# Expert passes of a two-layer diffusion block: TensorE's gate and up halves as one loop body, eight weight slots, the light pass third

### Which function is being tuned?

```python
def moe_swiglu(h, router, w1, w3, w2):
    ...
    logits = (t @ router).astype(jnp.float32)
    top_val, top_idx = lax.top_k(logits, TOP_K)
    gates = jax.nn.softmax(top_val, axis=-1)
    ...
    def one_block(args):
        xi, e = args
        return (jax.nn.silu(xi @ w1[e]) * (xi @ w3[e])) @ w2[e]
```

### What does the change do?

1. **Gate and up share a body.** The gate half takes the up half's order (`k` = 0 to 5 for both `s`, then 6 and 7 for `s` = 0, then for `s` = 1), and outside pass 0 both halves are one loop over `z` with two turns (`half_pass`). For this a unit `u` of gate and unit `u` + 8 of up must lie in the same slot, so every pass but 0 goes round eight slots (`FIRST` = 1). The waits take `z` into account; `m_silu` starts at 6, so that the first turn's wait for it is met.
2. **Four wide passes as one loop.** The light pass in the middle becomes pass 2 (`MID` = 2). TensorE's code is pass 0 (light, written out), pass 1 (wide), pass 2 (light), a loop over `n` for passes 3 to 6 (wide), pass 7 (light). SP loads passes 1 to 6 in its loop.
3. **The gather moves** behind the up half, into banks 0 and 1 (after the first two of DVE's products, `m_mul`), and the wait for `m_stage` ahead of the down matrix goes; the next pass's first gate matmul waits for it instead.

```diff
-MID = 4
+MID = 2
-FIRST = NE - 2
+FIRST = 1
+HALF = KT - 2 + PASSES * GT
 def used(u):
-    if u < KT:
-        return u + 1 if u < KT - 1 else 2 * KT - 3
     if u < 2 * KT:
-        return 2 * KT - 3 + (u - KT + 1 if u < 2 * KT - 2 else 2 * KT - 6 if u == 2 * KT - 2 else 2 * KT - 4)
-    return u + 2 * KT - 6
+        z, k = u // KT, u % KT
+        return z * HALF + (k + 1 if k < KT - 2 else HALF - 2 if k == KT - 2 else HALF)
+    return 2 * HALF + u - 2 * KT + 1
...
             item_load(0, True)
             sp.wait_ge(items_rd, 3)
-            for n in range(1, FIRST):
-                item_load(n, True)
...
+            act.sem_inc(m_silu, NH)
...
-                    act.activation(stage[:, 0:512], ps[6][:, :], ACT.Copy)
-                    act.activation(stage[:, 512:768], ps[7][:, 0:256], ACT.Copy).then_inc(m_stage, 1)
+                    act.activation(stage[:, 0:512], ps[0][:, :], ACT.Copy)
+                    act.activation(stage[:, 512:768], ps[1][:, 0:256], ACT.Copy).then_inc(m_stage, 1)
...
-            def gather_next(n, straight):
-                pe.wait_ge(m_ya, n + 1)
-                pe.wait_ge(m_yb, n + 1)
-                if straight and n == 0:
-                    pe.wait_ge(tok_rd, 2)
+            def gather_next(n, groups):
+                pe.wait_ge(m_mul, n * NH + (NH + 2))
                 pe.wait_ge(m_sel, n * 3 + 4)
-                for t in range(LIGHT // 32 if straight and n + 1 == MID else GT):
+                for t in range(groups):
...
-                        if k == 0:
-                            pe.wait_ge((m_mul, m_silu)[z], n * NH + (b + 1))
+                        if k == 0 and straight:
+                            pe.wait_ge((m_mul, m_silu)[z], n * NH + (z * NH + b + 1))
+                        elif k == 0:
+                            pe.wait_ge(m_mul, n * NH + (b + 1))
+                            pe.wait_ge(m_silu, z * NH + (n * NH + (b + 1)))
+                            if b == 0:
+                                pe.wait_ge(m_stage, n)
+                                pe.wait_ge(m_x, n * 2 + 2)
...
-                pe.wait_ge(m_x, 1 if straight and n == 0 else n * 2 + 2)
-                for k in range(KT):
-                    columns(0, k, 0, True)
-                    ins = columns(0, k, 1, False)
-                    if k < KT - 1:
-                        ins.then_inc(m_use, 1)
-                for k in range(KT - 2):
-                    columns(1, k, 0, True)
-                    columns(1, k, 1, False).then_inc(m_use, 1)
-                    if k == 1 and not last:
-                        gather_next(n, straight)
-                for s in range(PASSES):
-                    for k in (KT - 2, KT - 1):
-                        columns(1, k, s, s == 0)
-                if last:
-                    pe.wait_ge(m_ya, n + 1)
-                    pe.wait_ge(m_yb, n + 1)
+                def half_pass(z):
+                    for k in range(KT - 2):
+                        columns(z, k, 0, True)
+                        columns(z, k, 1, False).then_inc(m_use, 1)
+                    for s in range(PASSES):
+                        for k in (KT - 2, KT - 1):
+                            columns(z, k, s, s == 0)
+                if straight:
+                    pe.wait_ge(m_x, 1)
+                    for z in range(2):
+                        half_pass(z)
                 else:
-                    pe.wait_ge(m_stage, n + 1)
+                    with pe.Fori(0, 2) as z:
+                        half_pass(z)
+                if not last:
+                    if straight and n == 0:
+                        pe.wait_ge(tok_rd, 2)
+                    gather_next(n, next_groups)
+                pe.wait_ge(m_ya, n + 1)
+                pe.wait_ge(m_yb, n + 1)
...
-            for n in range(FIRST):
-                item_pe(n, True, n in (0, MID))
+            item_pe(0, True, True)
+            item_pe(1, False, next_groups=LIGHT // 32)
+            item_pe(MID, False, True)
...
-            with pe.Fori(FIRST, last_n) as n:
+            with pe.Fori(MID + 1, last_n) as n:
                 item_pe(n, False)
             item_pe(last_n, False, True, True)
```

More of the change, by code:

```diff
@@ L77 @@
 assert MU % NARROW == 0 and PASSES * FB * P == D_FFE and PASSES * FB * D == KT * UNIT
+HALF = KT - 2 + PASSES * GT
 def used(u):
-    if u < KT:
-        return u + 1 if u < KT - 1 else 2 * KT - 3
     if u < 2 * KT:
-        return 2 * KT - 3 + (u - KT + 1 if u < 2 * KT - 2 else 2 * KT - 6 if u == 2 * KT - 2 else 2 * KT - 4)
-    return u + 2 * KT - 6
+        z, k = u // KT, u % KT
+        return z * HALF + (k + 1 if k < KT - 2 else HALF - 2 if k == KT - 2 else HALF)
+    return 2 * HALF + u - 2 * KT + 1
 def gate_done(b):
-    return KT - 1 + b + 1
+    return KT - 2 + b + 1
 def up_done(b):
-    return used(KT - 1) + KT - 2 + b + 1
+    return HALF + KT - 2 + b + 1
 UPI = used(MU - 1)
@@ L2113, in product @@
                     dve.wait_ge(m_use, n * UPI + (UPI + up_done(b)))
-                    dve.wait_ge(m_silu, n * NH + (b + 1))
+                    dve.wait_ge(m_silu, n * NH + (NH + b + 1))
                     dve.tensor_tensor(hid[:, b, :], hid[:, b, :], ps[b][:, 0:FC], ALU.mult).then_inc(m_mul, 1)
@@ L2717, in gather_next @@
                         for q in range(4):
-                            ins = pe.matmul(ps[6 + t // 2][32 * q:32 * q + 32, o:o + 256],
+                            ins = pe.matmul(ps[t // 2][32 * q:32 * q + 32, o:o + 256],
                                             sel[:, h, 32 * t:32 * t + 32], htok[:, h, 256 * q:256 * q + 256],
@@ L2721, in gather_next, with item_pe, piece_at @@
                 ins.then_inc(m_gat, 1)
-            def item_pe(n, straight, light=False, last=False):
+            def item_pe(n, straight, light=False, last=False, next_groups=GT):
                 groups = LIGHT // 32 if light else GT
-                def piece_at(u, first):
+                def piece_at(u, first, z=0):
                     i = slot_of_unit(n, u, straight)
@@ L2735, in piece_at @@
                         pe.wait_ge(s_vec, 48)
+                    elif first and straight:
+                        pe.wait_ge(mslot_full[i], landings(n, u, straight))
                     elif first:
-                        pe.wait_ge(mslot_full[i], landings(n, u, straight))
+                        pe.wait_ge(mslot_full[i], z * 16 + landings(n, u, straight))
                     return aside[:, :] if aside_ else mslot[i]
                 def columns(z, k, s, first):
-                    w = piece_at(KT * z + k, first)
+                    w = piece_at(KT * z + k, first) if straight else piece_at(k, first, z)
                     for t in range(groups):
                         b = GT * s + t
-                        if k == 0:
-                            pe.wait_ge((m_mul, m_silu)[z], n * NH + (b + 1))
-                        if z == k == s == 0 and t == 1 and straight and n == 0:
+                        if k == 0 and straight:
[6 more added lines that the diff above has]
+                                pe.wait_ge(m_x, n * 2 + 2)
+                        if straight and n == 0 and z == k == s == 0 and t == 1:
                             pe.wait_ge(m_x, 2)
```

### What does the profiler show before the change?

The page is one execution under the profiler, slowest core; times in us unless marked ns, Lnnn a source line. Parts: engine busy times, 40 slices in busy tenths (PEclk is TensorE's granted clock), DMA queues, the critical chain, the costliest instruction groups (busy, mean ns, idle before and its releaser), DMA issues.

```text
span 1665.3 us, 28923 instructions
## 1 busy us (share of the span) xinstructions
PE 1618.4 (97%) x12452; PEld 964.3 (58%) x12452; DVE 673.6 (40%) x1219; ACT 393.4 (24%) x792; POOL 196.2 (12%) x261
## 2 busy tenths in 40 slices
PE   7999999999999999999999999999999999999978
PEld 4777666888888888665864444444444334444413
DVE  4634686889965676455242002020020201102006
ACT  4423584422222223347311010000101010010010
POOL 2316332011100110253100000000000000000010
PEclk9999999999999999999999999999999999999989
DMA  9645400645464659022689999999999999999996
GB/s 357 221 159 199 143 2 1 202 136 183 166 210 165 202 177 328 33 71 120 277 345 420 425 426 425 426 426 426 426 414 421 425 425 426 425 426 425 426 424 285
DMA packets 113400, 483.65 MB, mean 290 GB/s; under 512 B 6560, under 2 KB 46240, under 8 KB 88832
## 3 DMA queue, kind: packets, MB, share of 16 engines
q1 hardware_dynamic: 110464, 478.10, 72.0%
q0 software_dynamic: 1344, 3.67, 0.7%
q10 hardware_dynamic: 1472, 0.11, 0.1%
HBM read 471.38 MB, written 10.49 MB: 289 GB/s over the span
## 4 chain that ended last, share of the span: by engine, by line
PE 87%; DMA 6%; DVE 3%; ACT 2%; POOL 2%; issue 1%; SPq 0%; POOLq 0%; ACTq 0%; DVEq 0%
PE ps L2753 29%; PE ps L2798 9%; PE ps L2519 7%; PE ps L2520 7%; PE ps L2521 7%; DMA ring<-in_moe_w 5%; PE ps L2804 4%; PE ps L2354 2%; PE ps L2270 2%; PE ps L2272 2%; PE ps L2271 2%; PE ps L2340 2%; PE ps L2384 2%; PE ps L2449 1%; PE ps L2408 1%; PE ps L2718 1%
## 5 line engine op out<-in xcount | busy, mean ns | idle before, releaser
L2115 DVE TENSOR_TENSOR ring_aside<-ring_aside,ps 128x448 f32<-128x448 f32 x48 | 28.9, 607 | 463.6 <-PE ps L2753 462.1
L2753 PE MATMUL ps<-ring_up,ring 128*32 128x448 f32 x1984 | 190.0, 539 | 1.1 <-DMA ring_up<-in_moe_w 1.1
L2753 PE MATMUL ps<-ring 128*32 128x448 f32 x1700 | 167.8, 547 | 6.5 <-DMA ring<-in_moe_w 5.8
L2753 PEld LDWEIGHTS ps<-ring_up,ring 128*32 128x32 f32 x1984 | 76.9, 110 | 110.8 <-issue 105.5
L2519 PE MATMUL ps<-hTh,fsa 128*128 128x512 f32 x328 | 127.7, 389 | 0.3 <-DVE hTl L1873 0.3
L2521 PE MATMUL ps<-hTl,fsa 128*128 128x512 f32 x328 | 127.6, 389 | 0.0
L2753 PEld LDWEIGHTS ps<-ring 128*32 128x32 f32 x1700 | 66.2, 111 | 103.9 <-issue 93.3
L1299 ACT ACTIVATE fsa<-ring 128x1024 fp32r<-128x1024 f32 (+2 forms) x73 | 68.8, 944 | 233.2 <-PE ps L2521 232.2
L1463 DVE SCALAR_TENSOR_TENSOR scr<-ring,scond,scr 128x512 f32<-128x512 f32 x140 | 120.1, 892 | 1.2
L1415 ACT ACTIVATE ytok<-ps 64x512 f32<-64x512 f32 x15 | 8.9, 593 | 430.2 <-PE ps L2804 311.2
L2753 PE MATMUL ps<-ring_hi,ring 128*32 128x448 f32 x1088 | 105.2, 539 | 3.1 <-DMA ring_hi<-in_moe_w 3.1
(11 more groups left out here) (405 smaller groups left out, 2749.7 us busy)
## 6 DMA issues: line engine op xcount, KB each, us to landing
ring_up<-in_moe_w SPq DMA_DIRECT2D x68, 1792.0 KB, 22.9
ring<-in_moe_w SPq DMA_DIRECT2D x61, 1792.0 KB, 22.3
ring_hi<-in_moe_w SPq DMA_DIRECT2D x40, 1792.0 KB, 22.8
ring<-in_ada_w SPq DMA_DIRECT2D x23, 2048.0 KB, 7.9
ring_o<-in_moe_w SPq DMA_DIRECT2D x20, 1792.0 KB, 21.4
ring<-in_ffn_w_gate SPq DMA_DIRECT2D x11, 1024.0 KB, 5.3
ring<-in_ffn_w_up SPq DMA_DIRECT2D x11, 1024.0 KB, 7.8
ring<-in_ev_w_in SPq DMA_DIRECT2D x5, 2048.0 KB, 7.8
```

Source lines behind the costliest of these rows:

```text
L2753: ins = pe.matmul(ps[b][32 * q:32 * q + 32, c0:c0 + cn], xg[:, k, 32 * t:32 * t + 32], rows, start=(k == 0), stop=(k == KT - 1))
```

### What were the times without the change?

| | us |
|---|---|
| median of 3 runs | 1669.15 (1668.28 to 1669.43) |
| the profiled execution, its own time | 1667.26 |
| its span, first to last instruction | 1665.3 |
| PE busy | 1618.4 (97% of the span) |
| DVE / ACT / POOL busy | 673.6 / 393.4 / 196.2 |
| moved by DMA | 483.65 MB |

### What did the forecast say?

The weight stream bounds the kernel; slots cover TensorE's 6 us a pass behind. Profiled 1667.3 - 3 (pages) + 2 (dry engines) + 1 (clock) + 0 = 1667.3; median 1.9 above, 1669.2; with half the turns' 1.4, 1670 us, range 1664 to 1680.

### Faster or slower?

About level: a run takes 0.28% more time than it did.

The change made the kernel a little slower: 1673.13 us against 1668.70, ratio 1.0028 [1.0019, 1.0038]; run again on another chip, it stood at 1672.34 against 1668.66, 1.0022 [1.0012, 1.0031]. The profiled execution after took 1674.24 us, its span 1672.0. Now the rows that answer to those of before.

What follows compares the result with a forecast made beforehand.

Steps and rivals of the forecast that it cites:

- the same: Whole kernel: a time between 1665.8 and 1672.5 us, which a measurement cannot tell from no change; chance 0.48.
- likeliest case: Whole kernel: loop turns hidden, page gain against dry engines; 1666 to 1674 us, chance 0.55.
- Fetched code: Expert passes: 26 code pages fetched instead of 64, a gain taken as 3 us, between 1.5 and 9.5.
- Dry engines: Late pass 6, early pass 7: eight slots and four wide passes leave the DMA engines without transfers, 2 us lost.
- sign of being wrong: Landing times falling faster than 6.5 us a pass, passes 3 to 6 over 111.5 us, or clock low into pass 3.
- floor: Weight transfers: least time from issue to landing, 6.6 us; above it slow TensorE passes cost nothing.
- such pauses: Gate half: units 6 and 7 freed together, up to 5 us later than before, taken as inside the bounds.
- Loop turns: Passes 3 to 6: seven jumps back to a loop body's start, hidden behind queued matmuls; nothing taken, upper end 1.4 us.
- moved gather: Behind the up half: its waits are met early, so it costs nothing; up to 2 us a pass if cover failed.
- rivals of missed code: TensorE's loops: outer loop's code not kept, 1679 or 1674 us, chance 0.22; no expert loop turn finds code, 1692, 0.08.
- TensorE's clock: Light pass 2: waits for weights lower the clock, starting the four wide passes 0 to 5 us late; 1 taken.
- third rival: Expert passes: slots suffice and pages cost more, 6 to 7 us gained, 1663 to 1665 us; chance 0.15.

Runs made afterwards that it cites:

- written out form: The changed kernel with TensorE's two loops written out; 1672.37 us against 1668.66 for the kernel before, ratio 1.0020.
- e6: The changed kernel with every expert pass on two token groups, third group left out; 1662.53 us against 1668.95 for the kernel before, ratio 0.9960.
- the last version: The changed kernel with light pass 3, passes 1 to 3 written out with ten slots, passes 4 to 6 looped with eight; 0.9987, again 0.9986.

### Why was the prediction right or wrong?

The forecast was 1670.0 in a range of 1664 to 1680, with "the same" as likeliest; the time came out 3.1 us above it and beyond the bound for slower, though inside the likeliest case's own 1666 to 1674. The mechanism, page gain against dry engines, was the right one; the dry engines' term of the sum was mis-sized, and two terms had been added that do not add. That the total still came near is partly luck: a gain that did not last and a loss that was too small.

- **Fetched code.** Right in count: 27 pages, forecast 26 (its parts add up to 6676 records, not 6550, which is 26 pages too). The price, 0.11 us by the medians and 0.18 by the landings, is above what 3 us for 38 pages made it (0.08) and inside the bounds of 0.04 to 0.25; 37 pages come to 4.1 us at the lower price. But it was entered as time of the kernel, and that failed: TensorE's own passes set the time from 1160 on, and the written out form with its 37 pages more took the same time. The table shows both: up to the start of pass 6 the changed kernel's transfers need 5 us less than the written out form's, and by the end that lead is gone.
- **Dry engines: the step that failed.** The loss was put at 2 us; by the rates it was 9.7, in pass 6, the down half of pass 5 and the start of pass 7. The landings agree: against the pace without pages (e6) pass 6 loses 5.3 and pass 7 loses 4.3, 9.6 in all. The top was forecast at 30.9 and came to 32.0; the fall was forecast at 6.5 a pass and came to about 7, which the prediction had named as a sign of being wrong. The saved pages are part of that: they entered the fall with their bytes alone, 104.3 us a pass for the transfers, where a pass without pages takes 103.9, and 110.8 - 103.9 is 6.9. What was counted as a gain thus emptied the slots sooner. The larger error was the floor, taken as 6.6, a transfer alone; the landing times stopped falling at 9 to 10.4, near two transfers, one of 4.3 us behind another. The text had this as its other bound (6.6 + 4.3, a loss of 6.0) and chose 2. Even that bound was too low. One reason shows in pass 6: the slots of the gate half's last two units come free together, so after an issue at 1490.8 us the next ones come at 1498.3 and 1499.8, and one landing follows the last by 6.6 us instead of 4.3. There the landing time stood at 10 us; the same pause lost nothing in pass 5, where it stood at 14.7. The prediction had taken such pauses to lie inside its bounds; how the rest of the loss divides is not shown.
- **The sum.** 9.7 lost and 4.1 gained would be 5.6 us; the two comparisons gave 4.4 and 3.7. The price of 0.11 was too low for this: by the landings the saved pages are worth 1.4 to 1.7 us in each of passes 2, 4, 5 and 6, some 6 us, and 9.6 less 6 is the 3.6 us that the table has between the two kernels.
- **Loop turns and the moved gather.** Right at nothing: no gap at the halves, none ahead of the gather, 110.80 us a pass, no page in passes 4 to 6, and the same time written out. Both rivals of missed code fall. The rule that the prediction cited from the Trainium skill ("Runtime: NRT & Kernel Launch", Instruction fetch mechanics), a stall for a taken branch outside two pages, does not show here: by the 256 records a page that the earlier trace rows give, the outer body spans six pages and turned three times without a fetch. The eight pages that the same section gives TensorE agree with it.
- **TensorE's clock.** The forecast loss of 1 us did not appear. Pass 2 was granted 0.98 and pass 3 the full 1.00; the chain goes through transfers until 1160.36, so work lost in pass 2 was covered.
- **The third rival, that the slots suffice,** falls with eight slots and four passes; with three passes and a full reserve it nearly holds (the last version).
- **What bounds the kernel.** "The bound is the weight stream" holds for the kernel before, 105.4 us a pass throughout. Of the changed kernel it holds up to 1160 us and again in pass 7; between them TensorE is the bound.

### What carries over to other kernels?

When two engines are within a few per cent of each other, count the reserve between them in time and follow it pass by pass: a saving on one side is worth its price only in the stretch where that side sets the time, and where the reserve is gone, savings and losses no longer add. Do not let a reserve fall to the time of one transfer: here two under way, 9 to 10 us, was the floor, and even that was not enough where slots came free in clumps. Where a light stage refills the reserve, its place in the order decides, and fewer slots and a longer run of heavy stages have to be costed together.

### What did the hardware show that was not expected?

The outer loop's body on TensorE, with 768 matmul and load records for the two halves, 96 for the gather and 672 for the down half, is six pages at the 256 records of the earlier trace rows; it turned three times without a fetched page and without a gap in the chain. Fetched code held up a full weight stream in steps, some 1.5 us after every eighth page, with nothing to see after the seven between. And the time from issue to landing does not tell the rate by itself. In the down half of pass 5 of the changed kernel, 1437:1452 and 1452:1464, it was much the same, and the rate was not:

```profile
1437.00:1452.00 15.00, 15.00 (x148) 5.49 (x143) 0.00 (x0) 0.00 (x0) 0.00 (x0) 1.00 0.97 370
1452.00:1464.00 12.00, 12.00 (x120) 4.36 (x116) 0.28 (x1) 0.20 (x1) 0.00 (x0) 1.00 1.00 423
```

```profile
DMA to landing us min/median/max: 9.0/9.6/10.7
DMA to landing us min/median/max: 8.2/9.0/9.9
```

With some two transfers under way (rate times landing time over 1.835 MB) the engines moved 423 GB/s in one stretch and 370 in the other. How many they need under way to stay full is not shown.
